# Wider ranking steps, a four-block gather and deferred slot rows in a mixture-of-experts router

## The chip, the cores and the metric

The kernel runs on one core of one Trainium2 chip. The metric is the device time of one execution in microseconds (us); less is better. A core has TensorE (PE, matrix products), VectorE (DVE), ScalarE (ACT), GpSimd (POOL) and SyncE (SP, which here issues the weight transfers). The engines run side by side and wait for each other by semaphores.

## What is computed

The reference is a first block (a hybrid mixer and a product-key feed-forward layer) and a second block of two layers, each with a mixer and a grouped mixture of experts over 256 tokens of 1024 features. The change lies in the mixture of experts, which runs twice:

```python
def grouped_moe(x, router_w, router_bias, w_gate, w_up, w_down):
    aff = jax.nn.sigmoid((x2 @ router_w).astype(jnp.float32))
    sel = (aff + router_bias).reshape(-1, N_GROUPS, EXPERTS_PER_GROUP)
    grp_score = jnp.sum(lax.top_k(sel, 2)[0], -1)
    g_idx = jnp.argmax(grp_score, -1)
    in_grp = jnp.take_along_axis(sel, g_idx[:, None, None], axis=1)[:, 0]
    _, local = lax.top_k(in_grp, TOP_K)
    ...
    def step(acc, ew):
        h = jax.nn.silu(x2 @ wg_e) * (x2 @ wu_e)
        return acc + (h @ wd_e) * g_e[:, None], None
```

There are 16 experts in 4 groups of 4; a token picks one group and two experts in it.

## The kernel before

**Precision.** A large product is made of three fp32r products: each operand is split into a high part (a copy) and a low part (the rest). For the streamed weights `split_hi` (L530, ScalarE) writes the high part and `split_lo` (L536, VectorE) the low part of a half, which is 128 x 1024 numbers (512 KB). SyncE loads halves into a ring of six slots (L656); the slot of half x is free for half x+6 when the low part of x is made. There are four buffers for high parts and four for low parts, so that `split_hi` of half x waits until TensorE is done with half x-4. `three` (L777 to L779) issues the three products.

**Layout of the expert stage.** `experts(layer)` stands once for each engine. Tokens are put into slots: block g of 128 slots is for group g, and a fifth block takes a group's tokens beyond 128. TensorE gathers the features of the slots' tokens by a product with a matrix of zeros and ones (`pick_t`), then runs `one_pass` for each of the four blocks: for each of the four experts of its group a gate product (bank 0), an up product (bank 1), a turn of the hidden rows (L1140) and a down product. One pass takes 48 halves. A fifth pass stands in a branch that a flag takes when some group has more than 128 tokens; in the runs here it isn't taken (812 weight loads in the page, which is the number without it).

**The routing, in order.** The steps up to the first up product of pass 0 are:

1. `mix_rows`: two tiles of rows are scaled (L1712 on ScalarE, L2391 on VectorE), turned (`turn_rows`, L1102) and written to `h` with scale and shift (`row_features`, L1720 on ScalarE, L2399 on VectorE). ScalarE loads the table of Sigmoid (L1699) ahead of `row_features`.
2. TensorE: router product (L1182, 32 instructions), transposes of `h` (L1189), each followed by copies to high and low parts (L1807 on ScalarE, L2425 `xt_low` on VectorE).
3. VectorE: `sel` (L2429) and `ranks`: for each group of four values two comparisons of 16 elements (L2442, L2443), then products, sums and a reduce (L2447 to L2449); then group scores and ranks of groups (up to L2460, `groups_ready`).
4. TensorE: the number of earlier tokens in each group (L1199, `places_ready`). VectorE meanwhile: `xt_low(0)`, `xt_low(1)` and five steps for the gates (L2464 to L2470); then ten small steps to `slot_id` (L2474 to L2483), then `pick_t` over 640 slots and a diagonal matrix of slot numbers (L2487, L2488, `slots_made`).
5. TensorE: the slot numbers as a row (L1206) and the gate of each slot (L1211), and then the gather (L1227): for each of eight feature tiles k and both parts two products of 512 columns and two of 128 columns, the fifth block. ScalarE copies three results of each k (L1814 to L1816), VectorE one (L2508). VectorE makes from the slot row the matrix `pick_s` (L2500), which is first used at the end of the stage (L1243).
6. TensorE: the first gate product straight from the gathered tiles (`up_(layer, 0, 0, 0, -4, ...)`, halves 0 to 3 of the stage), then the wait for the copy of block 0 into `xh` and `xl` (L1820, L2515), and then pass 0, whose first product is the up product.

`keep_busy(count, bank)` (L812) issues that many products of zeros with 512 columns, which nobody reads. The halves 0 to 3 are split on ScalarE before the gather and on VectorE between its copies.

## Time and profile before

| | us |
|---|---|
| median of 3 runs | 2204.57 |
| lowest and highest run | 2203.13, 2208.32 |
| profiled execution, own time | 2204.61 |
| its span in the trace | 2202.8 |
| busy in the span: PE, DVE, ACT | 2112.6, 1593.2, 1295.9 |
| routing and gather, layer 0 (from 1384.4 to 1433.4) | 49.0 |
| routing and gather, layer 1 (from 1859.5 to 1908.0) | 48.5 |

The span is the time from the first to the last instruction of the trace; 1.8 us of the execution lie around it. The routing stretches run from the last product of the mixer's output to the first up product of pass 0. A row of the timeline gives the start in us, the duration, the engine, the line, the operation with its tiles, and in brackets the idle time of the engine before it and what ended it. A matmul's duration includes its way through the array: products of 512 columns that follow each other start about 0.23 us apart, though one takes 0.39 us.

### The profile page before, as it was taken

How to read it: one execution, taken by the hardware profiler on the slowest of the kernel's cores; microseconds unless marked ns; L12 is line 12 of the kernel's file. 1: busy time of each engine (PE TensorE's matmuls, PEld its weight loads, DVE VectorE, ACT ScalarE, POOL GpSimd, SP SyncE). 2: the span in 40 equal slices, each digit the busy share in tenths (PEclk: the TensorE clock that was granted, in tenths of full speed). 3: DMA queues.
4: the chain of work that ended last, by engine and by line, in shares of the span. 5: the costliest groups of instructions: out<-in, count | busy, mean ns of one | idle time of the engine just before them, and what ended most of it. 6: DMA issues, size and time to landing. Idle time of an engine off the chain costs nothing. (4 is left out here: it accounts for less than half of the span.)

```text
span 2202.8 us, 36763 instructions
## 1 busy us (share of the span) xinstructions
PE 2112.6 (96%) x12918; PEld 1876.2 (85%) x12918; DVE 1593.2 (72%) x2335; ACT 1295.9 (59%) x1991; POOL 14.7 (1%) x35
## 2 busy tenths in 40 slices
PE   7999998999999999999999899899999998999998
PEld 6999987999999999888888697778887896788886
DVE  4665466589987888555555498599998564799996
ACT  4334544444557777444444555488886564688884
POOL 1000000000000000000000000000000000000000
PEclk8999999999999999999999999899999998899999
DMA  5445523455554444555555431299998541499994
GB/s 187 169 160 168 171 77 115 165 177 184 181 172 137 142 141 138 193 194 194 190 192 195 146 115 67 68 347 364 367 361 318 174 140 49 161 366 362 367 364 173
DMA packets 119652, 437.94 MB, mean 199 GB/s; under 512 B 13482, under 2 KB 13525, under 8 KB 118896
## 3 DMA queue, kind: packets, MB, share of 16 engines
q1 hardware_dynamic: 117504, 426.82, 55.4%
q0 software_dynamic: 2032, 9.54, 1.3%
q8 instruction: 77, 1.26, 0.2%
q14 instruction: 39, 0.32, 0.0%
HBM read 432.63 MB, written 3.67 MB: 198 GB/s over the span
## 5 line engine op out<-in xcount | busy, mean ns | idle before, releaser
L530 ACT ACTIVATE wh<-ring 128x1024 fp32r<-128x1024 f32 x812 | 856.7, 1059 | 549.4 <-PE bank L779 542.0
L536 DVE TENSOR_TENSOR lows<-ring,wh 128x1024 fp32r<-128x1024 f32 x372 | 454.3, 1224 | 316.6 <-ACT wh L530 315.4
L777 PE MATMUL bank<-xh,wh 128*128 128x256 f32 x2080 | 602.3, 290 | 24.2 <-DVE xl L588 13.1
L778 PE MATMUL bank<-xl,wh 128*128 128x256 f32 x2080 | 591.9, 285 | 0.0
L536 DVE TENSOR_TENSOR wl<-ring,wh 128x1024 fp32r<-128x1024 f32 x440 | 530.9, 1223 | 81.9 <-ACT wh L530 75.9
L779 PE MATMUL bank<-xh,lows 128*128 128x256 f32 x1824 | 519.5, 285 | 0.0
L777 PE MATMUL bank<-wh,xh 128*128 128x512 f32 (+1 forms) x1232 | 469.8, 381 | 3.9 <-DVE xl L2515 1.3
L779 PE MATMUL bank<-wh,xl 128*128 128x512 f32 (+1 forms) x1232 | 465.3, 378 | 0.0
L777 PEld LDWEIGHTS bank<-xh,wh 128*128 128x128 f32 x2080 | 402.7, 194 | 29.6 <-issue 23.3
L778 PEld LDWEIGHTS bank<-xl,wh 128*128 128x128 f32 x2080 | 402.7, 194 | 2.5 <-issue 2.4
L779 PEld LDWEIGHTS bank<-xh,lows 128*128 128x128 f32 x1824 | 353.4, 194 | 0.0
L777 PEld LDWEIGHTS bank<-wh,xh 128*128 128x128 f32 x1232 | 231.7, 188 | 50.6 <-issue 4.1
L779 PEld LDWEIGHTS bank<-wh,xl 128*128 128x128 f32 x1232 | 231.7, 188 | 45.5
L778 PE MATMUL bank<-wl,xh 128*128 128x512 f32 (+1 forms) x624 | 238.9, 383 | 0.0
L778 PE MATMUL bank<-lows,xh 128*128 128x512 f32 (+1 forms) x608 | 226.3, 372 | 0.0
L778 PEld LDWEIGHTS bank<-wl,xh 128*128 128x128 f32 x624 | 117.3, 188 | 24.0
L778 PEld LDWEIGHTS bank<-lows,xh 128*128 128x128 f32 x608 | 114.5, 188 | 20.4 <-issue 0.5
L777 PE MATMUL bank<-wh 128*128 128x512 f32 x256 | 102.6, 401 | 5.3 <-DVE wh L2542 5.3
L779 PE MATMUL bank<-wh 128*128 128x512 f32 x256 | 102.5, 400 | 0.0
L778 PE MATMUL bank<-wl,wh 128*128 128x512 f32 x256 | 102.2, 399 | 0.0
L779 PE MATMUL bank<-xh,wl 128*128 128x256 f32 x256 | 72.3, 283 | 0.0
L2211 DVE TENSOR_TENSOR h<-const,slot_t 128x512 f32<-128x512 f32 x86 | 57.9, 687 | 12.9 <-PE bank L989 12.8
(330 smaller groups left out, 2086.5 us busy)
## 6 DMA issues: line engine op xcount, KB each, us to landing
ring<-in_weights SPq DMA_DIRECT2D x812, 512.0 KB, 4.2
bias_rows<-big POOLq DMA_DIRECT2D x1, 1536.0 KB, 6.3
h<-in_x POOLq DMA_DIRECT2D x1, 1024.0 KB, 8.4
big<-in_keys POOLq DMA_DIRECT2D x1, 1024.0 KB, 5.4
kept_h<-big POOLq DMA_DIRECT2D x1, 1024.0 KB, 5.0
h<-kept_h POOLq DMA_DIRECT2D x1, 1024.0 KB, 5.0
pre_t<-in_last POOLq DMA_DIRECT2D x1, 1024.0 KB, 5.0
att_t<-bias_rows POOLq DMA_DIRECT2D x8, 128.0 KB, 2.4
```

The source lines that it names most:

```text
L530: nc.scalar.activation(hi, ring[:, x % RING, :], ACT.Copy).then_inc(hi_ready, 1)
L536: nc.vector.tensor_tensor(lo, ring[:, x % RING, :], hi.bitcast(F32), ALU.subtract)\
L777: nc.tensor.matmul(out, w[0], x[0], start=start, stop=False, **kw)
L778: nc.tensor.matmul(out, w[0], x[1], start=False, stop=False, **kw)
L779: return nc.tensor.matmul(out, w[1], x[0], start=False, stop=stop, **kw)
L2211: vx.tensor_tensor(onehots(g)[c], C("iota").unsqueeze(1).broadcast_to([P, GROUP, P]), slot_t[:, c, g * GROUP:(g + 1) * GROUP].unsqueeze(2) ...
```

## The change

It does the following in both layers.

- **Table and splits.** ScalarE loads the Sigmoid table after `row_features`. Both engines split halves 0 and 1 of the stage ahead of their wait for the router's result, and VectorE splits 2 to 5 after the gather's copies.
- **Filler products.** `keep_busy` calls are 5, 6 and 3 around the turns and before the router (before: 4), 7 instead of 8 before the places, 11 instead of 8 before the slots, and 4 ahead of the first gate.
- **Ranks.** One subtraction over all groups, two fused steps and the reduce replace the comparisons by group. The choice of the top two and the steps to `slot_id` are fused too (the constant `base` is shifted for it); the group's base is worked out before the wait for the places.
- **Order.** The gates, the flags and the low parts of the second half of the features move behind `slots_made`, between the gather's copies.
- **Gather.** Products of 512 columns alone, banks 0, 1 and 4, 5 in turn. ScalarE copies the high parts and the odd tiles' low parts, VectorE the even tiles' low parts. The fifth block is gathered in its branch.
- **Slot row and slot gates** come after the first gate product. The diagonal is made on ScalarE. ScalarE copies the slot row to `root`, and GpSimd makes `pick_s` from it.
- Block tiles `now_h`, `now_l` take the place of a part of `xh`, `xl`.

```diff
 def mix_rows(layer):                                  # ScalarE
-                load_table(ACT.Sigmoid)
                 for tt in range(TT):
                     row_features(name, tt, "ln_mix_g", "ln_mix_b", 8 * layer)
+                load_table(ACT.Sigmoid)
...
 def experts(layer):                                   # TensorE
+                keep_busy(5, 3)
                 turn_rows(f"mix{layer}", 0)
-                keep_busy(4, 3)
+                keep_busy(6, 3)
                 turn_rows(f"mix{layer}", 1)
+                keep_busy(3, 3)
...
-                keep_busy(8, 0)
+                keep_busy(7, 0)
                 pe.wait_ge(groups_ready, layer + 1)
...
-                keep_busy(8, 0)
+                keep_busy(11, 0)
                 pe.wait_ge(slots_made, layer + 1)
+                for k in range(DT):
+                    if k % 4 == 0:
+                        pe.wait_ge(xt_lo, 4 * layer + 2 + k // 2)
+                    if k >= 2:
+                        pe.wait_ge(gat_hi, DT * layer + k - 1)
+                        if k % 2 == 0:
+                            pe.wait_ge(gat_lo, 4 * layer + k // 2)
+                    for v, b_ in zip((xth, xtl), (0, 1) if k % 2 == 0 else (4, 5)):
+                        for tt in range(TT):
+                            last = nc.tensor.matmul(bank[b_][:, :], v[:, tt, k * P:(k + 1) * P],
+                                                    pick_t[:, tt, 0:4 * P], start=(tt == 0), stop=(tt == 1))
+                    last.then_inc(gat_ready, 1)
+                keep_busy(4, 6)
+                pe.wait_ge(gat_hi, DT * (layer + 1))
+                pe.wait_ge(gat_lo, 4 * (layer + 1))
+                up_(layer, 0, 0, 0, -4, (gxh, gxl))
+                pe.wait_ge(slots_diag, 2 * (layer + 1))
+                pe.wait_ge(gates_ready, layer + 1)
                 ...                                    # slot row and slot gates
-                (the gather with its fifth block, and the first gate)
                 pe.wait_ge(xg_ready, 5 * layer + 1)
...
 def experts(layer):                                   # ScalarE
+                for x in range(2):
+                    split_hi(sc, 2 * C0[f"moe{layer}"] + x)
                 sc.wait_ge(logits, layer + 1)
...
+                sc.wait_ge(slots_made, layer + 1)
+                for tt in range(TT):
+                    act_(silu[:, tt * P:(tt + 1) * P], ident, ACT.Copy, scale=slot_id[:, tt:tt + 1])\
+                        .then_inc(slots_diag, 1)
                 for k in range(DT):
                     sc.wait_ge(gat_ready, DT * layer + k + 1)
+                    ins = act_(gxh[:, k, :], bank[4 if k % 2 else 0][:, :], ACT.Copy)
+                    if k % 2:
+                        ins = act_(gxl[:, k, :], bank[5][:, :], ACT.Copy)
+                    ins.then_inc(gat_hi, 1)
...
+                act_(now_h[:, :, :], gxh[:, :, 0:P], ACT.Copy).then_inc(xg_hi, 1)
+                sc.wait_ge(slot_row, layer + 1)
+                act_(slot_row_s, bank[3][:, T:2 * T], ACT.Copy).then_inc(row_copied, 1)
                 first_gate(layer, 0, 6)
...
 GpSimd
+                pool.wait_ge(row_copied, layer + 1)
+                for i in range(5):
+                    ins = nc.gpsimd.tensor_scalar(pick_s[:, i, :], slot_row_s, float(-i * P), C("row"),
+                                                  ALU.add, ALU.is_equal)
...
 def experts(layer):                                   # VectorE
+                for x in range(2):
+                    split_lo(ve, 2 * C0[f"moe{layer}"] + x)
                 ve.wait_ge(affin, layer + 1)
...
+                    own(vx.tensor_tensor(apart..., v4.unsqueeze(2)..., v4.unsqueeze(3)..., ALU.subtract))
+                    own(vx.scalar_tensor_tensor(ties..., apart..., 0.0, C("lower")..., ALU.is_equal, ALU.mult))
+                    own(vx.scalar_tensor_tensor(apart, apart, 0.0, ties, ALU.is_gt, ALU.add))
+                    own(vx.tensor_reduce(out, apart.rearrange("p (n m) -> p n m", m=EPG), AX.X, ALU.add))
...
+                own(vx.tensor_tensor(tmp8b, grank, C("base"), ALU.mult))
+                own(vx.tensor_reduce(first, ..., AX.X, ALU.add))
                 xt_low(0)
                 xt_low(1)
+                ve.wait_ge(places_ready, layer + 1)
+                own(vx.tensor_tensor(tmp8, bank[3][:, 32:40], grank, ALU.mult))
+                own(vx.tensor_reduce(place, ..., AX.X, ALU.add))
+                own(vx.scalar_tensor_tensor(first, place, P - 0.5, first, ALU.is_lt, ALU.mult))
+                own(vx.scalar_tensor_tensor(slot_id, first, 3.0 * P, place, ALU.add, ALU.add))
...
+                for tt in range(TT):
+                    ins = vx.tensor_scalar(pick_t[:, tt, 0:4 * P], slot_no[:, 0:4 * P], slot_id[:, tt:tt + 1],
+                                           None, ALU.is_equal)
+                ins.then_inc(slots_made, 1)
                 (over, the fifth block of pick_t)
+                gather_low(0)
+                xt_low(2)
+                xt_low(3)
+                gather_low(2)
                 (five steps for the gates)
+                gather_low(4)
                 (four steps for the flags)
+                gather_low(6)
+                for x in range(2, 6):
+                    split_lo(ve, 2 * C0[f"moe{layer}"] + x)
                 ve.wait_ge(sg_ready, layer + 1)
                 own(vx.tensor_copy(slot_gate[:, :], bank[2][:, 0:5 * NE]))
                 ve.wait_ge(xg_hi, 5 * layer + 1)
+                vx.tensor_copy(now_l[:, :, :], gxl[:, :, 0:P]).then_inc(xg_ready, 1)
```

## Rows read from the trace of the kernel before

**Rows 1.** Busy time by stretch, pass 0: us, PE, PEld, DVE, ACT, POOL, PEclk, DMA, GB/s.

```profile
1445.00:1520.00 75.00, 75.00 (x333) 60.55 (x332) 69.75 (x65) 61.01 (x66) 0.00 (x0) 1.00 0.97 366
```

**Rows 2.** Costliest groups of the page: busy, mean ns | idle before, releaser.

```profile
L530 ACT ACTIVATE wh<-ring 128x1024 fp32r<-128x1024 f32 x812 | 856.7, 1059 | 549.4 <-PE bank L779 542.0
...
L536 DVE TENSOR_TENSOR wl<-ring,wh 128x1024 fp32r<-128x1024 f32 x440 | 530.9, 1223 | 81.9 <-ACT wh L530 75.9
```

**Rows 3.** Busy time by stretch, cut where the granted clock changes.

```profile
1390.90:1401.10 10.20, 9.79 (x46) 9.80 (x47) 2.41 (x21) 3.26 (x10) 0.54 (x1) 0.50 0.29 103
...
1411.30:1418.20 6.90, 6.90 (x25) 5.93 (x25) 3.16 (x8) 1.87 (x6) 0.00 (x0) 0.51 0.00 0
...
1700.00:1705.00 5.00, 4.11 (x11) 3.29 (x12) 0.84 (x2) 0.00 (x0) 0.00 (x0) 0.66 0.42 140
...
1865.90:1868.70 2.80, 2.34 (x21) 2.34 (x22) 0.08 (x1) 1.81 (x6) 0.00 (x0) 1.00 0.00 0
1868.70:1875.50 6.80, 6.80 (x32) 6.19 (x32) 3.69 (x28) 2.73 (x6) 0.00 (x0) 0.50 0.00 0
...
1882.40:1892.60 10.20, 10.20 (x41) 9.23 (x39) 4.73 (x14) 1.66 (x6) 0.00 (x0) 0.50 0.00 0
```

**Rows 4.** Timeline, layer 0: table load, row features, router.

```profile
1388.36 1.28 ACT L1699 ACT_TABLE_LOAD   x1
...
1389.76 2.89 ACT L1720 ACTIVATE h<-bank,vec 128x128 f32<-128x128 f32 x8
...
1391.31 7.01 PE L1182 MATMUL bank<-router,h 128*128 128x16 f32 x32 [1.82 <-ACT h L1720]
```

**Rows 5.** Timeline, layer 0: selection scores, and the step after sixteen comparisons.

```profile
1398.58 0.19 DVE L2429 TENSOR_TENSOR small<-small,rbias 128x32 f32<-128x32 f32 x1 [7.66 <-ACT small L1802]
...
1400.30 0.29 DVE L2447 TENSOR_TENSOR pre_t<-pre_t,const 128x128 f32<-128x128 f32 x1
```

**Rows 6.** Timeline, layer 0: places, filler, slot numbers.

```profile
1403.30 1.28 PE L1199 MATMUL bank<-small,const 128*128 128x4 f32 x10
...
1404.43 1.89 PE L812 MATMUL bank<-zeros 128*128 128x512 bf16 x8
...
1405.64 0.17 DVE L2475 TENSOR_TENSOR small<-bank,small 128x8 f32<-128x8 f32 x1
...
1407.44 0.55 DVE L2487 TENSOR_SCALAR wh<-slot_t,small 128x640 fp32r<-128x640 f32 x1
```

**Rows 7.** Timeline, layer 0: slot row, slot gates, gather and its copies.

```profile
1408.90 0.71 PE L1206 MATMUL bank<-pre_t,const 128*128 128x128 f32 x4 [2.58 <-DVE pre_t L2488]
...
1409.45 2.55 PE L1211 MATMUL bank<-small,wh 128*128 128x16 f32 x20
...
1414.68 0.60 ACT L1814 ACTIVATE gxh<-bank 128x512 fp32r<-128x512 f32 x1 [8.73 <-PE bank L1227]
1414.75 0.69 DVE L2508 CAST gxl<-bank 128x512 fp32r<-128x512 f32 x1 [1.94 <-PE bank L1227]
...
1418.92 0.85 PE L1227 MATMUL bank<-wh,xh 128*128 128x512 f32 x4
```

**Rows 8.** Timeline, layer 0: first gate and first up product.

```profile
1427.02 0.49 PE L777 MATMUL bank<-wh,gxh 128*128 128x512 f32 x1 [1.02 <-ACT gxl L1816]
...
1432.38 0.69 DVE L2515 CAST xl<-gxl 128x1024 fp32r<-128x1024 f32 x1
...
1433.40 0.50 PE L777 MATMUL bank<-wh,xh 128*128 128x512 f32 x1 [0.64 <-DVE xl L2515]
```

**Rows 9.** Timeline, layer 1: selection scores, slot row, first gate.

```profile
1871.50 0.19 DVE L2429 TENSOR_TENSOR small<-small,rbias 128x32 f32<-128x32 f32 x1 [5.52 <-ACT small L1802]
...
1881.83 0.73 PE L1206 MATMUL bank<-pre_t,const 128*128 128x128 f32 x4 [2.14 <-DVE pre_t L2488]
...
1901.58 0.49 PE L777 MATMUL bank<-wh,gxh 128*128 128x512 f32 x1 [1.02 <-ACT gxl L1816]
```

**Rows 10.** Groups of GpSimd: busy, mean ns | idle before.

```profile
L723 POOL MEMSET ones_d<- 128x128 f32 x1 | 0.2, 224 | 0.0
```

More of the change, by code:

```diff
@@ L1167, in up_ @@
                     for k in range(2):
-                        last = three(bank[which][:, :], [v[:, 2 * i + k, 0:P] for v in src or (xh, xl)],
+                        last = three(bank[which][:, :], [v[:, 2 * i + k, 0:P] for v in src or (now_h, now_l)],
                                      [v[:, k, :] for v in w], i + k == 0, i + k == 4)
@@ L1249, in experts @@
                 with pe.If(fifth > 0):
+                    for b_, v in ((6, xth), (3, xtl)):
+                        for k in range(DT):
+                            out = bank[b_ + (1 if b_ == 6 else -1) * (k // 4)]
+                            for tt in range(TT):
+                                last = nc.tensor.matmul(out[:, k % 4 * P:(k % 4 + 1) * P],
+                                                        v[:, tt, k * P:(k + 1) * P],
+                                                        pick_t[:, tt, 4 * P:5 * P],
+                                                        start=(tt == 0), stop=(tt == 1))
+                    last.then_inc(fifth_t, 1)
                     pe.wait_ge(xg_ready, 5 * layer + 5)
```

148 lines of the change are left out of this document (55 added, 93 removed).

## The prediction

> **What bounds the kernel now.** I read the page first (groups of instructions), then busy time by stretch, then the timeline of both routing stages. In the passes TensorE is busy all the time: 75.00 of 75 us, 333 products, so one each 0.225 us, at the full granted clock, while the transfers are busy to 0.97 [rows 1]. ScalarE's wait before its weight splits is ended by TensorE, and VectorE's by ScalarE [rows 2]; so TensorE sets the pace there, and what comes sooner than it wants changes nothing. The routing stage ahead of pass 0 is different. It is a chain from engine to engine: features, router, ranks, places, slots, gather, first gate, copy of block 0, first up product. TensorE waits in it, and its clock is granted at half for 10.2 and 6.9 us in layer 0 and for 6.8 and 10.2 us in layer 1 [rows 3]. All that the change touches lies in this chain; from the first up product on, everything keeps its distance. So I move the time of that product, in both layers. The profiled execution took 2204.61 us for a span of 2202.8, and the median of the runs is 2204.57; the sum made against the one holds for the other.
>
> **Features to selection scores.** The table load is 1.28 us and its first use some 0.1 more, ahead of the row features [rows 4]; behind them, it lets the features start at 1388.4 instead of 1389.8. The eight take 2.89 us, the first four half of it, so the router can start at 1390.0 instead of 1391.3. At full clock 21 router products took 2.34 us [rows 3], 0.11 each, so 32 take 3.6; at half clock 32 took 7.0 [rows 4]. The fillers cover the gaps ahead of the router, in which nothing ran (1.82 us before the router alone [rows 4]), so I take the full clock: results at 1393.7 (1397.0 at half). But other work now stands in front of their use. ScalarE: features until 1391.3, table 1.4, two weight splits of 1.06 [rows 2] until 1394.8, then the sigmoid. VectorE: the low parts of the same halves, 1.22 each [rows 2], behind the high parts: 1393.8 to 1396.2. The scores start at 1396.2, where they started at 1398.58 [rows 5]: 2.4 us gained (1.3 if the router runs at half clock). In layer 1 the same steps, 475.05 us later, give 1871.25 against 1871.50 [rows 9]: 0.25 gained, since there the router had the full clock for its first 21 products. The splits moved forward are what eats this gain; they cost nothing elsewhere, as both engines waited there.
>
> **Ranks.** From the scores' start to the step after the sixteen comparisons are 1.72 us, of which the scores are 0.23 and the comparisons 1.49 [rows 5]. One wide subtraction of 128 elements takes their place, by the steps of that width (0.29 us [rows 5], with its wait 0.32). The next three stay three: 1.17 gained. Two small steps (0.22 each with their wait) become one, and the second ranking, four comparisons in 0.47, gets one step of 0.22: 0.25 more. Together 1.65 us a layer. I see no reason for more; a fused step of 128 elements that takes twice as long would take back 0.6.
>
> **Places to slots.** From the places' product to the slot row's were 5.6 us [rows 6, 7]: 1.3 for two low parts, 1.05 for five gate steps, ten steps of 0.2, four steps of `pick_t` and the diagonal in 1.4. Now: two steps (0.4), low parts (1.3), four steps (0.8), two of `pick_t` (0.48 each, one 0.08 into the other: 0.9) are 3.4 from the ranks' end; the places' product (1.28 [rows 6]) is done within the first 1.7. The gain is 2.2 us. What is late next is TensorE: 1.15 for the places and 11 fillers, whose eight took 1.89 [rows 6], that is 0.21 each: 3.5 us, just behind VectorE. At half clock the fillers would take 4.7 and cost 2.4 more.
>
> **Slots to first gate.** Before: 18.1 us in layer 0 (1408.90 to 1427.02) and 19.75 in layer 1 [rows 7 to 9]. Now the slot row and slot gates (3.1 us at full clock: starts 1408.90 and 1409.45, the latter 2.55 long [rows 7]) are gone from here. The gather has four products of 0.225 to 0.23 a tile, 0.91 us. The tile of before took 1.37 (group after group of four, two to a tile, 0.69 apart, the row being 0.85 long with its drain [rows 7]). But ScalarE needs two copies for an odd tile, 0.60 and 0.49 after it, and a bank pair comes back two tiles later: tile 3, 5 and 7 wait 0.35 to 0.43 us each. Following it tile by tile, tile 7 starts 7.7 us after the start, its results stand at 8.8, the last two copies end at 9.9, the gate starts at 10.0. VectorE's copies (0.69 [rows 7]) end before they are wanted, with the moved low parts and gate steps between them (3.7 for the copy of tile 2, which tile 4 wants at 4.05: the tightest place). With 0.15 until the start this is 10.1: 8.0 gained in layer 0 and 9.65 in layer 1, whose slot gates and first tiles lay in a stretch at half clock [rows 3]. The gather moves two low halves ahead in the transfers' queue: the ring's slots for halves 8 to 11 come free 13 us or more sooner than before, those for 12 and 13 by 11, so SyncE's queue stays ahead of TensorE.
>
> **First gate to first up product.** Before 6.4 us (1427.02 to 1433.40 [rows 8]): gate 5.6, then the wait for the copy of block 0 (0.69 us) and 0.33. Now gate 5.6, slot row and gates 3.1, copy of the slot gates 0.25, copy of block 0 0.69, 0.33: 9.95. The loss is 3.55 us. Behind ScalarE's new wait for the slot row stand its splits of halves 6 and 7, the table load and the first silu: split 7 ends 2.1 us after the slot row's copy, and VectorE's low part of half 6 some 1.2 us behind its copy of block 0, while TensorE wants half 6 only 2.7 us after its start. So these hide. Behind VectorE's wait stands the same low part.
>
> **The sum.** Layer 0: 2.4 + 1.65 + 2.2 + 8.0 - 3.55 = 10.7 us. Layer 1: 0.25 + 1.65 + 2.2 + 9.65 - 3.55 = 10.2, less 0.6 for fillers that begin at half clock (the stretch that follows the router at 1868.7 [rows 3]): 9.6. Then the clock. The gap of 4.35 us between gate and up product holds only the small products of the slot gates and a wait. Where TensorE had such work or none, the clock was halved behind it: after the slot gates in both layers, for 6.9 and 10.2 us, and after a pause at 1698 in the stretch 1700 to 1705 [rows 3], where it was 0.66 in the mean. Full products at half clock lose half the time that they take: for 3.4 us (the 0.66 over 5 us) 1.7, for 6.9 us 3.4, of which a part falls on the wait. I take 2.5 us a layer, nearer to the row of layer 0, which has the same products. That leaves 8.2 + 7.1 = 15.3 us, and 2204.6 - 15.3 = 2189.3 us. The pass itself, `now_h` for `xh`, and the fifth block's branch (not taken) cost nothing: same sizes of copies, and none of the branch runs.
>
> **GpSimd.** The trace has no arithmetic of GpSimd; its nearest row is a memset of 128 columns in 0.224 us [rows 10]. An operation of 256 columns that also reads is at least twice that, 0.45 us, five of them 2.2. They start 6.5 us after the gate's start, while VectorE waits for the slot gates, and are first wanted 270 us later. So their own time hides, up to any length here; what is open is whether they slow VectorE.
> The Trainium skill ("SBUF — State Buffer", section "Who interferes with whom") says that a VectorE instruction with two inputs in SBUF, or in a two-port mode, and a GpSimd instruction that reads SBUF shut each other out, whichever comes second for the whole of the first. By it the copy of block 0 and the low parts that follow would each wait for one GpSimd operation. No row here shows it.
> As a mechanism of this kernel: VectorE's low part of a half is ready about 1.8 us before TensorE wants it (TensorE's three halves of 1.37 less 1.06 and 1.22). Five operations of 0.45 us delay it by less than that, and cost at most one delay, 0.45 us, at the copy of block 0.
>
> **The rivals.**
> A. The clock doesn't fall behind the gate, or falls in the wait alone. For it: fillers before, gate at full clock. Against: both stretches behind slot gates [rows 3]. 2204.6 - 20.3 = 2184.3 us.
> B. The clock is also at half during the gather or the fillers, as in both layers of before [rows 3]. For it: the router and ranks are still small work, and fillers at half clock hold the gather up by 2.4. Price: 2 to 3.5 us a layer, 2204.6 - 15.3 + 6 = 2195 us; with the full 3.4 behind the gate 2197.
> C. The chain doesn't matter, since the weight stream sets the end and only starts sooner. The transfers are busy to 0.97 [rows 1], but TensorE had no idle time there, and the ring frees sooner by more than the chain; this would give 2191 or less, so it joins the forecast. That the change does nothing would need a new wait of 15 us, which I find nowhere.
> D. Slower than before: GpSimd shuts VectorE out. Place: the first up product's copy and the low parts behind it. A layer gains 7.7 us; with 3.5 us in which VectorE waits anyway and 1.8 of slack, the five operations must together last over 13 us, 2.6 each, six times 0.45. At 4 us each it is 20 us, a loss of 7 a layer: 2219 us. Against it: the row of 0.224 us for 128 columns [rows 10].
>
> **Chances and range.** Forecast (with C) 0.62, A 0.13, B 0.20, D 0.03, and 0.02 for a wait that takes up the gain (within 0.2%). The forecast's own spread: 0 to 1 us for a wide step, 0.5 for GpSimd, 1.7 to 3.4 a layer for the clock, so 2186 to 2193. To hold 8 in 10 the range reaches to most of A and B: 2183 to 2197. About 0.2%, 4.4 us, is what a measurement of this kernel tells from no change. Faster 0.94, same 0.03, slower 0.03.
>
> **What would show it.** In the profile of the changed kernel, counted from the mixer's last product: the scores start 2.4 and 0.25 us sooner; ranks to places take 1.65 us less; the gather's start follows the ranks' end by 3.5; the first gate follows the gather's start by 10.0, with ScalarE as the releaser; the first up product follows the gate by 9.95; and the clock is full until the slot gates and at half behind them, for 3.4 to 7 us. The passes keep 0.225 us a product. I am wrong if the clock is at half within the gather, if VectorE is late with a copy there, if TensorE idles in the first half of pass 0, or if the passes take longer.

## The result, and the profile after

The changed kernel takes 2181.35 us (median of 4 runs, 2176.5 to 2184.36) against 2204.33 for the kernel before (4 runs, 2203.13 to 2208.32): a ratio of 0.9891, with an interval of 0.9866 to 0.9915. It is faster, by more than forecast (2189.3), and lies 1.65 us below the range. Its profiled execution took 2179.19 us, its span 2177.2, which is 25.6 us less than the span of before.

Time from start to start along the chain, by the timelines of the two profiled executions, in us, as layer 0 / layer 1:

| stage | before | forecast change | after | measured change |
|---|---|---|---|---|
| last mixer product to scores | 14.16 / 12.03 | -2.4 / -0.25 | 11.48 / 11.48 | -2.68 / -0.55 |
| scores to places | 4.71 / 5.27 | -1.65 / -1.65 | 3.09 / 3.09 | -1.62 / -2.18 |
| places to slot row (after: gather) | 5.61 / 5.06 | -2.2 / -2.2 | 3.32 / 3.32 | -2.29 / -1.74 |
| to the first gate | 18.12 / 19.75 | -8.0 / -9.65 | 10.51 / 10.50 | -7.61 / -9.25 |
| gate to first up product | 6.38 / 6.40 | +3.55 / +3.55 | 9.86 / 9.66 | +3.48 / +3.26 |
| up product to first turn | 11.30 / 11.30 | +2.5 / +2.5 | 13.92 / 12.39 | +2.62 / +1.09 |
| fillers at half clock | | 0 / +0.6 | | 0 / 0 |
| sum to the first turn | | -8.2 / -7.1 | | -8.10 / -9.36 |
| first turn to the first product behind pass 3 | 266.14 / 263.89 | 0 / 0 | 262.14 / 260.16 | -4.00 / -3.73 |

That is -17.5 us in the routing, where -15.3 was forecast, and -7.7 us in the passes, where nothing was. The last line ends with the first product behind pass 3, and so holds a wait for the branch of the fifth block, 0.7 to 3.5 us from start to start in these two traces. Up to the last product of pass 3 itself it is 263.20 us in both layers before and 258.64 and 259.24 after: -8.5 us. The rest of the 25.6 is -1.33 ahead of layer 0, +1.28 between the layers and -0.44 behind the last pass: parts that the change leaves alone, and whose length differs from kernel to kernel by as much (the work ahead of layer 0 took from 1382.6 to 1388.2 us in the traces of this study).

The timeline after, layer 0. Features, router and scores answer to [rows 4, 5], places and fillers to [rows 6], the slot row (L1238), slot gates (L1243) and gather (L1228) to [rows 7], the gate and the first up product to [rows 8].

```profile
1386.91 2.89 ACT L1743 ACTIVATE h<-bank,vec 128x128 f32<-128x128 f32 x8
...
1388.64 3.64 PE L1196 MATMUL bank<-router,h 128*128 128x16 f32 x32
...
1389.82 1.28 ACT L1722 ACT_TABLE_LOAD   x1
...
1392.29 2.36 DVE L542 TENSOR_TENSOR wl<-ring,wh 128x1024 fp32r<-128x1024 f32 x2 [2.70 <-ACT wh L536]
...
1394.57 0.18 DVE L2466 TENSOR_TENSOR small<-small,rbias 128x32 f32<-128x32 f32 x1
...
1397.66 1.28 PE L1213 MATMUL bank<-small,const 128*128 128x4 f32 x10 [2.07 <-DVE small L2490]
...
1398.80 2.53 PE L824 MATMUL bank<-zeros 128*128 128x512 bf16 x11
...
1400.98 0.81 PE L1228 MATMUL bank<-wh,xh 128*128 128x512 f32 x2
...
1406.73 0.74 PE L1228 MATMUL bank<-wh,xh 128*128 128x512 f32 x2 [0.25 <-ACT gxl L1844]
...
1410.84 0.59 ACT L1844 ACTIVATE gxl<-bank 128x512 fp32r<-128x512 f32 x1
...
1411.48 0.50 PE L789 MATMUL bank<-wh,gxh 128*128 128x512 f32 x1 [0.30 <-ACT gxl L1844]
...
1417.05 0.60 PE L1238 MATMUL bank<-pre_t,const 128*128 128x128 f32 x4
...
1417.49 2.30 PE L1243 MATMUL bank<-small,wh 128*128 128x16 f32 x20
...
1420.11 0.91 DVE L2541 CAST now_l<-gxl 128x1024 fp32r<-128x1024 f32 x1
...
1420.94 2.54 DVE L542 TENSOR_TENSOR wl<-ring,wh 128x1024 fp32r<-128x1024 f32 x2
...
1421.35 0.79 PE L789 MATMUL bank<-wh,now_h 128*128 128x512 f32 x1 [1.55 <-DVE now_l L2541]
```

The router's 32 products took 3.64 us, as forecast, and the scores start at 1394.57, when VectorE is through with the low parts of halves 0 and 1 (from 1392.29, 2.36 us): the splits moved forward set this point, as the prediction had it. From the slots on, TensorE starts the gather (1400.98) with its eleven fillers just done; in the gather ScalarE's copies are the releaser (0.25 us at tile 5, 0.30 ahead of the gate), and in front of the first up product the cast of `now_l` is (1.55 us). The first up product itself lasts 0.79 us: TensorE's clock has fallen.

Busy time by stretch of the kernel after (us, PE, PEld, DVE, ACT, POOL, PEclk, DMA share, GB/s). The third line answers to [rows 1].

```profile
1355.90:1420.70 64.80, 60.88 (x325) 46.27 (x324) 39.13 (x83) 37.96 (x63) 3.05 (x4) 1.00 0.29 98
1420.70:1427.60 6.90, 6.25 (x15) 4.92 (x16) 4.00 (x4) 2.95 (x4) 4.91 (x3) 0.51 0.49 154
...
1445.00:1520.00 75.00, 75.00 (x339) 61.54 (x338) 70.92 (x66) 61.56 (x66) 0.00 (x0) 1.00 0.99 375
1885.00:1888.40 3.40, 3.02 (x7) 2.45 (x8) 2.29 (x3) 1.15 (x3) 3.40 (x3) 0.50 0.30 83
1920.00:2140.00 220.00, 220.00 (x987) 180.48 (x986) 207.34 (x192) 180.31 (x191) 0.00 (x0) 1.00 0.99 371
```

In this execution router, ranks, places and gather ran at the full granted clock, in one stretch of 64.8 us; the traces of other kernels with the same fillers show that it need not be so (see the part on the fillers). The half clock (1.2 GHz of 2.4) comes behind the slot gates only, for 6.9 us in layer 0 and 3.4 in layer 1. And in the pass there are 339 products in 75 us, where [rows 1] has 333; TensorE was busy all the time in both. That line holds the part of the result that nobody had forecast. Two groups of the page show that the gate and up products now read `now_h`, and that they waited for 3.4 us in all, 2.9 of it for the first copy in the two layers:

```profile
L789 PE MATMUL bank<-wh,now_h 128*128 128x512 f32 x496 | 198.2, 400 | 3.4 <-DVE now_l L2541 2.9
L790 PE MATMUL bank<-wl,now_h 128*128 128x512 f32 x496 | 194.9, 393 | 0.0
```

### The profile page after: what moved, and what is told of

Read it like the earlier page. It is cut to its first block and busy times, and to the rows that moved or that the text cites. A ratio compares the mean times of both kernels' runs of the same rounds, so it can differ in the third digit from the quotient of the medians.

```text
span 2177.2 us, 36626 instructions
## 1 busy us (share of the span) xinstructions
PE 2091.6 (96%) x12886; PEld 1858.7 (85%) x12886; DVE 1580.1 (73%) x2273; ACT 1294.4 (59%) x1973; POOL 30.2 (1%) x45
## 5 line engine op out<-in xcount | busy, mean ns | idle before, releaser
L789 PE MATMUL bank<-wh,xh 128*128 128x512 f32 (+1 forms) x736 | 271.2, 368 | 2.6 <-DVE xl L2287 1.2
L791 PE MATMUL bank<-wh,xl 128*128 128x512 f32 (+1 forms) x736 | 269.4, 366 | 0.0
L789 PE MATMUL bank<-wh,now_h 128*128 128x512 f32 x496 | 198.2, 400 | 3.4 <-DVE now_l L2541 2.9
L790 PE MATMUL bank<-wl,now_h 128*128 128x512 f32 x496 | 194.9, 393 | 0.0
L791 PE MATMUL bank<-wh,now_l 128*128 128x512 f32 x496 | 194.9, 393 | 0.0
L791 PEld LDWEIGHTS bank<-wh,xl 128*128 128x128 f32 x736 | 138.5, 188 | 23.0
L789 PEld LDWEIGHTS bank<-wh,now_h 128*128 128x128 f32 x496 | 94.3, 190 | 22.9 <-issue 3.1
L791 PEld LDWEIGHTS bank<-wh,now_l 128*128 128x128 f32 x496 | 94.1, 190 | 20.3
L790 PEld LDWEIGHTS bank<-wl,now_h 128*128 128x128 f32 x496 | 94.4, 190 | 18.9
L789 PE MATMUL bank<-wh 128*128 128x512 f32 x256 | 102.1, 399 | 5.4 <-DVE wh L2568 5.4
```

The source lines that it names most:

```text
L789: nc.tensor.matmul(out, w[0], x[0], start=start, stop=False, **kw)
L790: nc.tensor.matmul(out, w[0], x[1], start=False, stop=False, **kw)
L791: return nc.tensor.matmul(out, w[1], x[0], start=False, stop=stop, **kw)
```

## Experiments

All ratios are to the kernel before in the same set of runs. A spacing is the mean time from the start of one product of 512 columns to the start of the next, between the first turn and the last product of pass 3, over about 1280 gate and up products and 630 down products; the products at a turn are left out.

### Why the passes became shorter: where the operands lie

In the timeline of the kernel before, TensorE's products in a pass start 0.233 us apart, but in the up stage of the first block, which has the same shape, 0.227:

```profile
999.99 0.39 PE L779 MATMUL bank<-wh,xl 128*128 128x512 f32 x1
1000.22 0.39 PE L777 MATMUL bank<-wh,xh 128*128 128x512 f32 x1
1000.45 0.39 PE L778 MATMUL bank<-lows,xh 128*128 128x512 f32 x1
1000.67 0.39 PE L779 MATMUL bank<-wh,xl 128*128 128x512 f32 x1
...
1949.99 0.39 PE L777 MATMUL bank<-wh,xh 128*128 128x512 f32 x1
1950.22 0.40 PE L778 MATMUL bank<-wl,xh 128*128 128x512 f32 x1
1950.45 0.39 PE L779 MATMUL bank<-wh,xl 128*128 128x512 f32 x1
1950.68 0.40 PE L777 MATMUL bank<-wh,xh 128*128 128x512 f32 x1
```

In the kernel after, the spacing is 0.2275 us for gate and up products and 0.2334 for down products (before: 0.2333 for both). What sets gate and up apart is that their stationary operand moved from `xh`, `xl` to `now_h`, `now_l`. I worked out the addresses of the tiles from their sizes (only the differences between them matter for what follows). Within 512 bytes, `xh`, `xl` and the hidden rows (the down products' stationary operand) begin at byte 128, and `wh2`, `wl2` (the weights' parts in this stage), `now_h` and `now_l` at byte 320. In the up stage of the first block the weights lie in tiles that begin at 128, as `xh` does. So the theory: a product is quick when its stationary and its moving operand have the same offset. Rivals: the packed layout of `now_h`, whose feature tiles lie 512 bytes apart instead of 1024, or the region it is in, or an effect of the changed order.

**b_pad**: the kernel before with 832 unused bytes in front of `wh2`, which brings `wh2` and `wl2` to byte 128. **a_pad**: the same in the kernel after.

```diff
         flags = sb("flags", [P, 2], I32)
+        gap = sb("gap", [P, 208])
         with nc.sbuf_tensor("big", [P, NK * T], F32) as big:
```

> The kernel before with 832 unused bytes ahead of wh2, so that wh2, wl2 and all tiles behind them start at the same offset within 512 bytes (128) as xh, xl and wh; before, they started at 320. In the passes the gate and up products followed each other by 0.233 us before and by 0.227 after the change; the down products by 0.233 in both. Theory of offsets: a product is quicker when its stationary and its moving tile have the same offset within 512 bytes (before: xh at 128, wh2 at 320; after: now_h at 320, wh2 at 320). Then gate, up, down, pw2 and w_o products all come to 0.227 here: 1536 gate and up, 768 down and 192 others, 0.0065 us each, 16 us less than before, about 2188. Rival theory of regions: it is where the stationary tile lies (xh in the low part of SBUF, now_h in the high part), or its packed layout; then the padding does nothing and the time stays at 2204 with 0.233.

> The changed kernel with the same 832 unused bytes. Theory of offsets: gate and up products stay at 0.227 (their tiles move together), down, pw2 and w_o products go from 0.2335 to 0.227: 960 times 0.0065, 6 us less than the changed kernel, about 2175. Theory of regions: no change, 2181.

**a_xh**: the kernel after, with the block's tiles back in the place of before.

```diff
-        now_h = sb("now_h", [P, DT, P], F32R)
-        now_l = sb("now_l", [P, DT, P], F32R)
+        now_space = sb("now_space", [P, 2, DT, P], F32R)
...
+        now_h, now_l = xh[:, :, 0:P], xl[:, :, 0:P]
```

> The changed kernel with the block of the pass kept in xh and xl again (as before, stride 256) instead of the new tiles now_h and now_l, whose space stays reserved so that nothing else moves. What the fifth block's branch would read is no longer there; the branch isn't taken. If the new tiles are the cause of the quicker passes (either theory), gate and up products go back to 0.233 and a layer's passes lengthen by 4 us: 8 to 10 us more than the changed kernel, about 2190, which is what I had forecast for the change without this effect. If the passes are quicker for another reason (the earlier weight stream, the state of the rings), it stays at 2181.

Then the unit of the effect, one execution each, with another number of unused bytes in the kernel before. **b_gap64**: 64 bytes (`[P, 16]`), `wh2` at byte 384. **b_gap320**: 320 bytes (`[P, 80]`), `wh2` at byte 128 of 512 but at another place within 2048 than in b_pad. **b_gap448**: 448 bytes (`[P, 112]`), `wh2` at byte 256.

> The kernel before with 64 unused bytes ahead of wh2: the moving tiles wh2, wl2 start at 384 within 512 bytes, the stationary tiles xh and wh at 128, a difference of 256 (192 in the kernel before, 0 with the padding of 832). If only an equal offset is quick, gate, up and down products stay at 0.233 us apart and a pass stage at 264 to 266 us. If a difference of 256 is as good as none, they come to 0.227 and the stage to 259.

> The kernel before with 320 unused bytes ahead of wh2: the same offset as xh within 512 bytes (128), but another within 2048 (1664 against 128). If 512 bytes are what counts, the products are at 0.227 as with 832 bytes, and a pass stage takes 259 us; if a larger unit counts, 0.233 and 264 to 266.

> The kernel before with 448 unused bytes ahead of wh2: the moving tiles start at 256 within 512 bytes, the stationary tiles at 128, a difference of 128. Differences of 0 and 256 gave 0.227 us a product, 192 gave 0.233. If the unit is 256 bytes, a difference of 128 is slow: 0.233 and 264 to 266 us a pass stage. If the unit is 128 bytes, it is quick: 0.227 and 257 to 261 us.

| | us (runs' range) | ratio (interval) | offset between operands, gate and up / down | spacing, gate and up / down | first turn to first product behind pass 3, layer 0 / 1 |
|---|---|---|---|---|---|
| before | 2204.33 | 1 | 192 / 192 | 0.2333 / 0.2333 | 266.14 / 263.89 |
| b_pad | 2191.8 (2187.91 to 2192.68) | 0.9934 (0.9908 to 0.996) | 0 / 0 | 0.2274 / 0.2267 | 259.11 / 258.95 |
| b_gap64 | 2193.87 (one) | | 256 / 256 | 0.2275 / 0.2268 | 258.98 / 256.87 |
| b_gap320 | 2192.86 (one) | | 0 / 0 | 0.2274 / 0.2267 | 261.53 / 256.52 |
| b_gap448 | 2203.64 (one) | | 128 / 128 | 0.2332 / 0.2334 | 266.68 / 263.60 |
| after | 2181.35 | 0.9891 (0.9866 to 0.9915) | 0 / 192 | 0.2275 / 0.2334 | 262.14 / 260.16 |
| a_pad | 2173.96 (2172.47 to 2178.99) | 0.9863 (0.9835 to 0.9891) | 0 / 0 | 0.2274 / 0.2267 | 261.05 / 257.61 |
| a_xh | 2187.99 (2185.11 to 2192.57) | 0.9919 (0.9893 to 0.9944) | 192 / 192 | 0.2333 / 0.2333 | 267.53 / 264.32 |

Beside b_gap64 and b_gap320 the kernel before took 2207.51 us, beside b_gap448 2208.24. Busy time over 220 us of layer 1's passes: first before, then b_pad, b_gap448 and a_xh, each in its own fence (columns as above).

```profile
1930.00:2150.00 220.00, 220.00 (x972) 177.49 (x971) 203.90 (x188) 178.07 (x189) 0.00 (x0) 1.00 0.98 364
```

```profile
1930.00:2150.00 220.00, 220.00 (x997) 182.09 (x996) 208.29 (x193) 182.41 (x194) 0.00 (x0) 1.00 0.99 376
```

```profile
1930.00:2150.00 220.00, 220.00 (x971) 177.58 (x970) 204.36 (x188) 178.27 (x189) 0.00 (x0) 1.00 0.98 366
```

```profile
1920.00:2140.00 220.00, 220.00 (x970) 177.49 (x969) 204.30 (x188) 178.11 (x189) 0.00 (x0) 1.00 0.98 364
```

TensorE is busy for 220.00 us in all four; only the number of products differs, 970 to 972 or 997. The timeline of b_pad has the quick spacing in the same place as the slow one above:

```profile
1949.65 0.39 PE L778 MATMUL bank<-wh,xh 128*128 128x512 f32 x1
1949.87 0.39 PE L779 MATMUL bank<-wl,xh 128*128 128x512 f32 x1
1950.10 0.39 PE L780 MATMUL bank<-wh,xl 128*128 128x512 f32 x1
1950.33 0.39 PE L778 MATMUL bank<-wh,xh 128*128 128x512 f32 x1
```

What follows. Unused bytes alone take 13.8 us from the kernel before (2205.59 to 2191.8), with `xh` and its layout as they were, so the layout and the order are not the cause; 12.0 of it lie in the passes of the two traces. The forecast for b_pad was 16 us: the spacing came as expected, the gain a little smaller. a_xh puts the effect back (both spacings 0.2333, and 6.6 us more than the kernel after, where 8 to 10 were expected). a_pad takes a further 7.4 us from the kernel after, where 6 were expected: in its trace 3.6 in the passes, and 2.9 since the clock did not fall behind the gate of layer 0 (next part), against which its work ahead of layer 0 was 3.2 longer. b_gap64 moved the offset by 64 bytes only and was quick, which speaks against the equal offset within 512 and for a unit of 256: a difference of 0 or 256 bytes is quick, 128 or 192 slow. b_gap448 was run to test this against "any change helps": it was slow, as the unit demands. Other differences were not tried. The offset of one operand alone does not explain it: with the weights at byte 320 the products are quick in the kernel after (stationary operand at 320) and slow in the kernel before (at 128), and with the stationary operand at 128 they are quick or slow as the weights move. The terms fit: 1488 gate and up products (three groups of 496) times 0.0058 is 8.6 us, against 7.7 measured in the passes (8.5 up to their last product) plus 0.3 a layer up to the first turn (11.30 before, 11.03 in b_pad). Why the chip does this is not shown. Weight loads run beside the products (PEld is busy for 177.49 of the 220 us in which PE is busy throughout), so two reads that collide would fit, but no run separates them. Nor does the finding carry over to narrower products: the kernel has about 240 products of 256 columns whose moving operand is `xh` and whose stationary one is `wl2`, and between 1248 and 1809 us they start 0.1171 us apart in the kernel before, at a difference of 192 bytes, and 0.1199 in b_pad and 0.1198 in b_gap64, at 0 and 256: there the equal offset is no gain but a small loss.

### Behind the slot gates: the clock

**a_fill**: six products of zeros behind the slot gates, in the wait for block 0.

```diff
                 last.then_inc(sg_ready, 1)
+                keep_busy(6, 6)
```

> The changed kernel with six filler products behind the slot gates, in the 1.4 us in which TensorE waits for the copy of block 0. The granted clock was at half for 6.8 us (layer 0) and 3.4 us (layer 1) from about the first up product on, which lengthened the stretch from it to the first turn from 11.3 to 13.9 and 12.4 us. If it is the idle time that halves the clock, the fillers hold it and 2.6 + 1.1 = 3.7 us come back, about 2178. If the small products of the slot gates alone are enough, the clock still falls and nothing changes, or 0.3 us are lost to the last filler.

Measured: 2177.13 us (2173.77 to 2179.38), ratio 0.9874 (0.9847 to 0.9901). Up product to first turn took 11.03 us in both layers (after: 13.92 and 12.39), gate to up 9.88 and 9.69 (after: 9.86 and 9.66). The timeline of a_fill in layer 0, and the stretch behind it:

```profile
1422.01 1.46 PE L824 MATMUL bank<-zeros 128*128 128x512 bf16 x6
...
1423.72 0.49 PE L789 MATMUL bank<-wh,now_h 128*128 128x512 f32 x1 [0.25 <-issue]
```

```profile
1423.70:1434.70 11.00, 10.98 (x48) 9.07 (x49) 9.97 (x10) 7.98 (x8) 5.04 (x3) 1.00 0.75 239
```

The fillers fit into the wait, cost nothing, and the clock stays at 1.00. The fall cost 2.9 us in layer 0 and 1.4 in layer 1 (13.92 and 12.39 less 11.03), 4.3 together; the medians differ by 4.2, though the intervals of the two ratios overlap. That this is no accident of one execution, the other traces show: in the six kernels that have the slot gates at this place and no fillers behind them (the kernel after, a_pad, a_xh, a_five, a_oldfill, a_dvepick) the clock was at half behind them in eleven of twelve layers, for 3.4 to 6.9 us, and with the six fillers (a_fill, a_pad_fill) in none of four. Whether the small products or the wait of 1.4 to 1.6 us behind them brings the fall, no run separates.

**a_pad_fill**: a_pad and a_fill together.

> The changed kernel with both findings: 832 unused bytes ahead of wh2, and six fillers behind the slot gates. They act in different stretches, so they should add: 7.4 us (2181.35 to 2173.96) and 4.2 (to 2177.13): about 2170.

Measured: 2174.95 us (2172.7 to 2177.82), ratio 0.9857 (0.9835 to 0.9879): a miss, 5 us above what the two gains add up to, and no better than a_pad within the runs' spread. The traces say why in part. In a_pad's profiled execution the clock happened not to fall behind the gate of layer 0 (up to turn 11.00 us), only in layer 1 (12.38); in a_pad_fill both are 11.03. So there the fillers gained 1.35 us, and the spans were 2173.1 and 2172.8. Whether the clock falls behind the same instructions differs from execution to execution and from kernel to kernel; what the fillers are worth on average beside the quick spacing stays open.

### The order of slot row and gather

**a_early**: the kernel after, with the slot row, the slot gates, the five gate steps and the fifth block of `pick_t` ahead of the gather again.

```diff
                 keep_busy(11, 0)
                 pe.wait_ge(slots_made, layer + 1)
+                pe.wait_ge(slots_diag, 2 * (layer + 1))
+                pe.wait_ge(gates_ready, layer + 1)
+                ...                                    # slot row and slot gates
...
                 up_(layer, 0, 0, 0, -4, (gxh, gxl))
-                pe.wait_ge(slots_diag, 2 * (layer + 1))
-                pe.wait_ge(gates_ready, layer + 1)
-                ...                                    # slot row and slot gates
```

> The changed kernel with slot row and slot gates ahead of the gather again, and with them the five gate steps on VectorE ahead of the wait for the places and the fifth block of pick_t ahead of slots_made. By the steps of my forecast: slots 1.05 + 0.5 us later, the diagonal on ScalarE 0.7 in the way, slot row and gates 3.1 ahead of the gather, and 3.5 less between gate and first up product: 1.9 us a layer more, if the clock is the same. If what the deferral does is move the half clock away from the gather, the gather is at half clock here for 3 to 7 us and the up products are not: gate 2 us later again, the stretch to the first turn 1.1 to 2.6 shorter. Together 1 to 3 us a layer, 2 to 6 us more than the changed kernel: 2183 to 2187.

Measured: 2183.89 us (2183.37 to 2186.16), ratio 0.9898 (0.9877 to 0.9919). From the scores to the first turn it took 42.3 and 41.1 us, the kernel after 40.7 and 39.0: 3.7 us more. The clock is now at half in the gather's first tiles, and the two products of a tile's part take 1.20 us where they took 0.81:

```profile
1407.68 0.68 PE L1222 MATMUL bank<-pre_t,const 128*128 128x128 f32 x4 [0.99 <-DVE wh L2517]
...
1411.33 1.20 PE L1240 MATMUL bank<-wh,xh 128*128 128x512 f32 x2
```

```profile
1409.30:1416.10 6.80, 6.80 (x22) 5.81 (x22) 1.89 (x3) 1.57 (x3) 0.00 (x0) 0.50 0.00 0
```

So the clock fell behind the small products at both places; ahead of the gather it slows the gather, and here the five gate steps and the fifth block of `pick_t` stand on the chain again too. How the 3.7 us divide between these no run tells. The medians (2.5 us apart) agree with the traces, though the intervals of the two ratios overlap.

### The fillers

**a_oldfill**: the kernel after with the fillers of before: 4 between the turns, 8 before the places, 8 before the slots, none elsewhere.

```diff
-                keep_busy(5, 3)
...
-                keep_busy(6, 3)
+                keep_busy(4, 3)
...
-                keep_busy(3, 3)
...
-                keep_busy(7, 0)
+                keep_busy(8, 0)
...
-                keep_busy(11, 0)
+                keep_busy(8, 0)
...
-                keep_busy(4, 6)
```

> The changed kernel with the filler products of before: 4 between the turns, 8 and 8, none ahead of the first turn, the router and the first gate. My forecast took the full clock from the router to the gather for granted because of the fillers. If they do it, the clock is at half here from the router on, as before: router 7.0 instead of 3.6 us at the worst (scores 1 us later, since the splits cover the rest), the gather's first tiles at 1.8 instead of 1.2 us: 2 to 5 us a layer, 2185 to 2191. If the shorter chain alone keeps the clock up, it stays at 2181.

Measured: 2182.04 us (2180.97 to 2186.04), ratio 0.9897 (0.9872 to 0.9923): not the 2185 to 2191 of the first case, but about the time of the kernel after, as in the second. The clock fell to half in the router (from 1391.1 on), but the scores start 11.49 us after the mixer's last product in both layers, as with the new fillers:

```profile
1389.56 5.62 PE L1194 MATMUL bank<-router,h 128*128 128x16 f32 x32 [0.31 <-ACT h L1740]
...
1398.22 1.89 PE L824 MATMUL bank<-zeros 128*128 128x512 bf16 x8
```

The router took 5.62 us instead of 3.64, which hides behind the splits of halves 0 and 1. TensorE then still had its eight fillers to run when the ranks were there, so the places came 1.2 us later (4.26 for 3.09), and the gather 0.4 sooner (2.94 for 3.32): 0.8 us a layer. The gather and the first gate took 10.40 and 10.45 us, as with the new fillers, at the full clock. So the gather keeps the full clock here without the additional fillers; that the shorter chain, with the slot row gone from in front of it, is what keeps it there is likely by a_early, but no run shows it alone.

The additional fillers do not guarantee the full clock either. In layer 0 of a_xh and a_dvepick, which have them all, it was at half for 6.9 and 6.8 us around the ranks, and the places came 4.16 us behind the scores, nearly as late as in a_oldfill; in layer 1 of a_xh it was at half ahead of and in the gather's first tile, and from the places to the first gate it took 15.5 us instead of 13.8. Two of these stretches of a_xh (columns as above):

```profile
1393.40:1400.30 6.90, 6.90 (x31) 5.74 (x31) 5.38 (x17) 5.40 (x10) 0.00 (x0) 0.51 0.84 280
1871.30:1874.70 3.40, 3.40 (x10) 1.93 (x9) 1.35 (x5) 0.69 (x2) 0.00 (x0) 0.50 0.00 0
```

### The fifth block

**a_five**: four more products of 128 columns a tile in the gather, into bank 2; nobody uses what they give.

```diff
                     for v, b_ in zip((xth, xtl), (0, 1) if k % 2 == 0 else (4, 5)):
                         ...
+                        for tt in range(TT):
+                            nc.tensor.matmul(bank[2][:, 0:P], v[:, tt, k * P:(k + 1) * P],
+                                             pick_t[:, tt, 3 * P:4 * P], start=(tt == 0), stop=(tt == 1))
```

> The changed kernel with four more products of 128 columns a tile in the gather, as the fifth block had (their result goes to bank 2 and isn't used). By the sum of my forecast a tile takes 1.37 instead of 0.91 us of TensorE; ScalarE's copies then no longer hold it up (which cost 1.3 in eight tiles): 3.7 - 1.3 = 2.4 us a layer, 4.8 in all, 2186. If ScalarE's copies set the pace anyway, nothing.

Measured: 2183.48 us (2179.61 to 2186.62), ratio 0.9898 (0.9871 to 0.9924). Gather to first gate took 12.29 and 12.28 us, 1.78 more than without them, where 2.4 was expected. The tiles are 1.38 us apart, as before. Without the fifth block they are 1.16 apart in the mean (1400.98 to 1409.12 for seven of them), and not 0.91 as four products alone would give, since every other tile waits for ScalarE's copies (the 0.25 us at 1406.73 in the timeline above, and again at 1409.12): 0.22 us a tile.

### Who makes `pick_s`

**a_dvepick**: VectorE makes `pick_s` straight from the bank, as before; the slot row's copy and GpSimd's operations are gone.

```diff
 GpSimd
-                pool.wait_ge(row_copied, layer + 1)
-                for i in range(5):
-                    ins = nc.gpsimd.tensor_scalar(pick_s[:, i, :], slot_row_s, float(-i * P), C("row"), ...
 ScalarE
-                act_(slot_row_s, bank[3][:, T:2 * T], ACT.Copy).then_inc(row_copied, 1)
 VectorE, ahead of its wait for the slot gates
+                ve.wait_ge(slot_row, layer + 1)
+                for i in range(5):
+                    ins = vx.tensor_scalar(pick_s[:, i, :], bank[3][:, T:2 * T], float(-i * P), C("row"), ...
```

> The changed kernel with pick_s made on VectorE from the slot row's bank again, in the wait for the slot gates; GpSimd does nothing there and ScalarE doesn't copy the row. In the changed kernel GpSimd's five operations took 7.4 and 8.0 us, 1.1 to 2.6 each, beside VectorE's copy of block 0 (0.91 and 0.69 us) and low parts (1.41 for one, 1.22 alone). If GpSimd shuts VectorE out, that is 0.2 to 0.4 us and no more; VectorE's own five take 2.05 us of the 2.2 that it waits. So within 0.5 us a layer of the changed kernel: 2180 to 2182. A gain of several us would say that GpSimd delayed the passes.

Measured: 2179.72 us (2177.62 to 2182.93), ratio 0.9885 (0.986 to 0.991); gate to up product 9.66 and 9.69 us. GpSimd's operations in the timeline of the kernel after, layer 0 (the second line is the third of the five, by itself), and then VectorE's in that of a_dvepick:

```profile
1418.18 7.42 POOL L759 TENSOR_SCALAR wh<-root,const 128x256 fp32r<-128x256 f32 x5 [27.49 <-ACT root L1851]
...
1420.45 2.62 POOL L759 TENSOR_SCALAR wh<-root,const 128x256 fp32r<-128x256 f32 x1
```

```profile
1420.50 2.05 DVE L2534 TENSOR_SCALAR wh<-bank,const 128x256 fp32r<-128x256 f32 x5 [0.79 <-PE bank L1233]
...
1422.91 0.69 DVE L2540 CAST now_l<-gxl 128x1024 fp32r<-128x1024 f32 x1
1423.53 2.35 DVE L542 TENSOR_TENSOR wl<-ring,wh 128x1024 fp32r<-128x1024 f32 x2
```

VectorE needs 2.05 us for the five, in a wait, and nothing is later for it. With GpSimd at work the cast of `now_l` took 0.91 us instead of 0.69 and the two low parts 2.54 instead of 2.35, in layer 0; in layer 1 the cast took 0.69 although a GpSimd operation was under way, and gate to up was 9.86 us in layer 0 and 9.66 in layer 1. Moving `pick_s` to GpSimd brings nothing and costs at most 0.2 us.

## Why the prediction was right and wrong

**The step that failed** is "The pass itself, `now_h` for `xh`, and the fifth block's branch (not taken) cost nothing", and with it "The passes keep 0.225 us a product". It compared sizes of copies and took the tiles for interchangeable. The new tiles lie at the offset of the weights, and the 1488 gate and up products that read them are each 0.0058 us quicker, 8.6 us in all, of which the stretch of the passes shows 7.7. The pace of 0.225 was also no pace of these products: 75 us over 333 mixes them with the short products of the turns. Read between like products, it was 0.2333, and the trace of before held both values for one shape (0.227 in the up stage of the first block). That difference was there to be asked about before the change was made.

**The routing chain** was forecast at -15.3 us and came to -17.5.
- Scores: the splits moved forward set the start, as said; 2.68 and 0.55 us gained for 2.4 and 0.25.
- Ranks and slots: -3.91 and -3.92 us for -3.85. The fused steps took no longer than plain ones (0.29 us at 128 elements), so the 0.6 us kept for that isn't needed.
- Gather: 10.5 us for 10.1, with ScalarE as releaser. The alternating tiles wait for its copies as forecast, and the last tile starts 0.4 later than in the working.
- Gate to up: 9.86 and 9.66 us for 9.95.
- The clock behind the gate: the mechanism was right, and a_fill shows it. Its price was 2.9 and 1.4 us for 2.5 each; layer 1 was half of what I took. The fall is of a length that differs from execution to execution, and I took layer 0's row for both.
- The 0.6 us for fillers at half clock in layer 1 was not needed: the clock was full there in this execution.

**The role of the fillers** was argued wrongly. They were to give the router the full clock, and by that the scores 1.1 us (2.4 gained against 1.3 at half clock); a_oldfill shows that the router may be 2 us slower and the scores stand at the same time, because the splits cover it. They are worth about 0.8 us a layer, at the places, and that only where they hold the clock: in layer 0 of a_xh and a_dvepick they did not.

**The rivals.** A (no fall behind the gate, 2184.3) is a_fill, without the passes' gain: a_fill's 2177.13 plus 7.7 is 2184.8. B (half clock in the gather or the fillers as well) did not come in the kernel after; one layer of a_xh has it (1.7 us from the places to the first gate), so that it stayed away from the profiled execution is in part luck. a_early, which has it with other costs beside it, is 1.6 and 2.1 us a layer longer up to the first turn. D (GpSimd shuts VectorE out) did not come either, though its operations took 1.13 to 2.96 us and not the estimate's 0.45 us: together 7.42 and 7.97 us, under the 13 from which that rival was to decide, and they took 0.2 us from VectorE at each of two places of layer 0.
The Trainium skill ("SBUF — State Buffer", section "Who interferes with whom") says that a VectorE instruction with two inputs in SBUF, or in a two-port mode, and a GpSimd instruction that reads SBUF exclude each other, and that whichever comes second is blocked until the first is done. The trace agrees in direction only. The cast of layer 0 (from 1420.11) met the last 0.34 us of a GpSimd operation and took 0.22 us longer, which fits; but the second low part behind it (1.41 us from 1422.07) lay beside GpSimd operations from its start to its end and lost only 0.2 us, and the cast of layer 1 came second and lost nothing. It is the GpSimd operation that stretched, to 2.62 and 2.96 us. The measurement decides.

**C** (the weight stream sets the end) did not come, but is nearer than before: with all products quick the transfers are busy to 0.99 at 376 GB/s, where they were to 0.98 at 364. In layer 1 b_pad gained 4.9 us in the passes, of 7.0 that 768 products at 0.0059 and 384 at 0.0066 make up, and 7.0 in layer 0. The missing 2 us lie not in the transfers but behind the last turn of pass 3, where TensorE waited for VectorE (2.95 us, 2.63 in layer 0) and then ran at half clock, its products 0.43 us apart. From that turn to the last product it took 11.3 us, where layer 0, with the full clock there, took 8.3. In b_pad's timeline and busy time:

```profile
2163.00 0.80 PE L778 MATMUL bank<-wh 128*128 128x512 f32 x1 [2.95 <-DVE wh L2543]
```

```profile
2162.10:2168.90 6.80, 5.90 (x14) 4.66 (x15) 0.84 (x2) 0.00 (x0) 0.00 (x0) 0.50 0.01 2
```

What the transfers may cost so far is a single short wait of TensorE in the passes (0.51 us at 1565.7 in the kernel after, where VectorE's low part was late and ScalarE had waited for a weight transfer shortly before).

## What to carry to other kernels

Take the pace of products between neighbours of one shape, in every stage, and ask about two values for one shape: where a stationary and a moving operand are used together in long streams, place their tiles at equal offsets within 256 bytes, which costs a few unused bytes (832 here, in a_pad, the fastest version: 2173.96 us, 0.9863 of before; 64 did the same in b_gap64). This is shown for fp32r products of 512 columns only; measure it for others. When tiles are moved, work out the addresses, as a gain or loss can come from them alone. Behind a run of small products, a few products of zeros in a wait that is there anyway keep the clock up (a_fill, 4.2 us; added to the padding they showed no gain), while fillers in front of work that something else covers bring little.

## What the runs showed of the hardware that I had not expected

- Products of 512 columns (fp32r) with a new stationary operand each start 0.2267 to 0.2275 us apart when the two operands' byte offsets are equal within 256, and 0.2333 when they differ by 128 or 192 (3%, or 13.8 us of 2205 here). Products of 256 columns did not gain (0.1199 us against 0.1171).
- A GpSimd `tensor_scalar` of 128 x 256 took 1.13 to 1.15 us at its shortest and up to 2.96 beside VectorE's two-input steps; VectorE does the same in 0.41 (2.05 for five).
- Behind the same small products, the half clock lasted 6.9 us in one layer, 3.4 in the other and did not come in a third case (a_pad, layer 0); six products of zeros in the wait behind them kept it away in four of four.
- The clock also fell behind a wait of 2.95 us at the last turn of b_pad's layer 1, for 6.8 us, and not behind one of 2.63 us at the same place of its layer 0: 11.3 us to the last product against 8.3.
